# Routed tokens fetched as rows by an indirect transfer and transposed, in place of a 0/1 product

**Profiler page.** How to read it: one execution, slowest core, us unless ns; L and a number is a source line. 1 busy time by engine, 2 the same in 40 slices (tenths; PEclk the granted TensorE clock), 3 DMA queues, 4 the chain that set the end, 5 groups by cost and what they waited for, 6 DMA issues and landing times.

```text
span 790.2 us, 11705 instructions
## 1 busy us (share of the span) xinstructions
PE 733.4 (93%) x4908; PEld 441.7 (56%) x4908; DVE 260.0 (33%) x730; ACT 164.4 (21%) x352; POOL 48.1 (6%) x34
## 2 busy tenths in 40 slices
PE   4999998898899999997999899999999899999996
PEld 2464455446644444434888688866644754444442
DVE  1128775412511111202334754433432521111101
ACT  2012445402011111112423342111111211111111
POOL 0010121000000000000000321102120000000000
PEclk9999999999899999999899999999999999999999
DMA  8969203005079999996005050050054139999911
GB/s 314 319 191 387 96 23 106 1 1 212 2 282 356 325 323 333 346 344 245 2 1 213 1 215 2 28 188 2 2 213 169 45 140 376 346 336 334 335 49 55
DMA packets 74130, 143.30 MB, mean 181 GB/s; under 512 B 13152, under 2 KB 14816, under 8 KB 73952
## 3 DMA queue, kind: packets, MB, share of 16 engines
q1 hardware_dynamic: 74080, 142.57, 51.0%
HBM read 141.52 MB, written 1.05 MB: 180 GB/s over the span
## 4 chain that ended last, share of the span: by engine, by line
PE 80%; DVE 8%; issue 6%; ACT 4%; DMA 1%; POOL 1%; DVEq 0%; POOLq 0%; ACTq 0%
PE bank L584 14%; PE bank L936 11%; PE bank L1714 8%; PE bank L561 8%; PE bank L607 7%; PE bank L569 7%; PE bank L992 4%; PE bank L1058 4%; PE bank L1880 3%; ACT work L1622 1%; PE bank L479 1%; PE bank L947 1%; ACT hT L395 1%; PE bank L461 1%; DVE work L638 1%
## 5 line engine op out<-in xcount | busy, mean ns | idle before, releaser
L584 PE MATMUL bank<-ring,work 128*64 128x512 f32 x512 | 113.4, 595 | 9.1 <-PE bank L607 7.3
L936 PE MATMUL bank<-hT,ring 128*128 128x256 f32 x384 | 92.8, 398 | 2.5 <-DVE work L1266 2.5
L584 PEld LDWEIGHTS bank<-ring,work 128*64 128x64 f32 x512 | 39.4, 137 | 81.7 <-issue 81.7
L936 PEld LDWEIGHTS bank<-hT,ring 128*128 128x128 f32 x384 | 74.5, 198 | 14.9 <-DVE work L1266 3.3
L1714 PE MATMUL bank<-ring,hT 128*128 128x512 f32 (+1 forms) x192 | 78.6, 563 | 1.0 <-ACT hT L401 1.0
L754 DVE TENSOR_TENSOR work<-work,bank 128x256 f32<-128x256 f32 x16 | 6.7, 421 | 198.6 <-ACT work L429 198.6
L561 PEld LDWEIGHTS bank<-work 128*128 128x128 f32 x512 | 58.4, 192 | 14.6 <-issue 11.4
L561 PE MATMUL bank<-work 128*128 128x128 f32 x512 | 61.4, 278 | 2.6 <-DVE work L739 2.6
L607 PE MATMUL bank<-ring,work 128*64 128x512 f32 x256 | 58.5, 598 | 1.4 <-ACT work L431 1.4
L569 PE MATMUL bank<-work 128*128 128x512 f32 x128 | 57.8, 594 | 1.4 <-ACT work L435 1.4
L1714 PEld LDWEIGHTS bank<-ring,hT 128*128 128x128 f32 x192 | 35.6, 190 | 36.8 <-issue 33.7
(11 more groups left out here) (295 smaller groups left out, 814.9 us busy)
## 6 DMA issues: line engine op xcount, KB each, us to landing
ring<-in_w_expert_in SPq DMA_DIRECT2D x32, 2048.0 KB, 10.7
ring<-in_w_expert_out SPq DMA_DIRECT2D x16, 2048.0 KB, 9.6
ring<-in_w_in_odd SPq DMA_DIRECT2D x8, 2048.0 KB, 9.7
ring<-in_w_in_even SPq DMA_DIRECT2D x5, 2048.0 KB, 10.4
ring<-in_w_out_even SPq DMA_DIRECT2D x2, 2048.0 KB, 14.2
ring<-in_w_out_odd SPq DMA_DIRECT2D x2, 2048.0 KB, 8.4
ring<-in_w_in_even SPq DMA_DIRECT2D x1, 1120.0 KB, 6.2
const<-in_tables SPq DMA_DIRECT2D x1, 1102.0 KB, 10.4
```

What stands on the lines that cost most here:

```text
L584: done = pe.matmul(bank[2][halves[e], :], picked[:, kt, halves[e]], by_k(slots[e])[:, kt, :], start=(kt == 0), stop=(kt == KT - 1))
L936: last = pe.matmul(bank[b % 2][:, 0:T], by_k(n % SLOTS)[:, k, p * P:(p + 1) * P], hT[:, k, :], start=(k == 0), stop=(k == KT - 1))
```

**Timings so far.**

| | us |
|---|---|
| median of 3 runs | 792.34 |
| lowest and highest | 790.13, 792.43 |
| the profiled execution | 792.21 |
| its span | 790.2 |
| PE busy | 733.4 |
| VectorE busy | 260.0 |
| ScalarE busy | 164.4 |
| POOL busy | 48.1 |

**Computes.**

```
h = rms_norm(x, gain)
group  = argmax over 4 groups of (h @ w_router_group + b)
e1, e2 = the best two of that group's 4 experts by (h @ w_router_expert + b)
y = sum over e in (e1, e2) of gate_e * ( silu(h @ w_in[e][:, :256]) * (h @ w_in[e][:, 256:]) ) @ w_out[e]
x = x + y
```

**Patch.**

- Normalised x (`xn`) is also stored to DRAM, in a tensor `token_rows` of 256 rows of 4 KB, by a transfer that POOL issues (`fetch_rows`).
- After the ranking, VectorE makes for each token its slot in each of its two experts as a 0/1 matrix (`slot_hot`), and the token's number at the expert's column (`expert_token`); PE multiplies the two into bank 3, which gives for each of the 128 slots of each pair the number of its token. VectorE copies this to `slot_token`, as integers. A slot without a token has number 0, and so fetches row 0.
- POOL fetches for each pair 128 rows from `token_rows` by an indirect transfer into `rows`, a double buffer; it asks for pair p when pair p - 2 has been transposed.
- `gather` becomes `turn_rows`: PE waits for the rows and transposes 8 blocks. `pick` and its VectorE instructions go. The gates' three steps move behind the copy of the token numbers.
- x is loaded in two transfers, one for each tile, and ScalarE waits for each by itself. PE multiplies zeros 24 times before the first transposes and 14 times after them (`warm`). The table WARM gives 12 products of zeros after the ranking in place of 20, and 20 more after the token numbers.
- Some semaphores are merged, and one wait that another covers goes.

```diff
+    token_rows = nc.dram_tensor("token_rows", (T, D), F32, kind="Internal").ap()
...
-        pick, at = cut(at, 2, TT, 2 * CAP)
+        slot_hot, at = cut(at, 2, TT, CAP)
+        expert_token, at = cut(at, 2, TT, NE)
+        rows, at = cut(at, 2, D)
...
+                if first:
+                    eng.wait_ge(S[f"x_landed{t}"], 16)
...
-        WARM = {"ffn norm": 36, "mix norm": 50, "router": 26, "places": 20}
+        WARM = {"ffn norm": 36, "mix norm": 50, "router": 26, "places": 12, "rows": 20}
...
+        def warm(pe, n):
+
+            tile = picked[:, 0, :].bitcast(BF16)
+            for _ in range(n):
+                pe.matmul(bank[7][:, 0:256], tile[:, 0:P], tile, start=True, stop=True)
...
+            pe.wait_ge(S["routed_ready"], 2 * l + 2)
+            for e in range(2):
+                for m in range(2 * TT):
+                    choice, t = divmod(m, TT)
+                    last = pe.matmul(bank[3][e * CAP:(e + 1) * CAP, 0:PAIRS], slot_hot[:, choice, t, :],
+                                     expert_token[:, choice, t, e:NE:2], start=(m == 0), stop=(m == 2 * TT - 1))
+            last.then_inc(S["ranked"], 1)
+            keep_warm(pe, WARM["rows"], 2)
...
-            def gather(p, k):
-
-                pe.wait_ge(S["picks_ready"], l * PAIRS + p + 1)
+            def turn_rows(landed_rows, k):
+
+                pe.wait_ge(S[f"rows_landed{k}"], landed_rows)
                 for g in range(2):
                     for kt in range(4 * g, 4 * g + 4):
-                        for t in range(TT):
-                            last = pe.matmul(bank[g][:, (kt % 4) * P:(kt % 4 + 1) * P], xn[:, t, kt * P:(kt + 1) * P],
-                                             pick[:, k, t, :], start=(t == 0), stop=(t == 1))
-                    last.then_inc(S["gathered"], 1)
+                        last = pe.transpose(bank[g][:, (kt % 4) * P:(kt % 4 + 1) * P], rows[:, k, kt * P:(kt + 1) * P],
+                                            ident)
+                    last.then_inc(S["rows_turned"], 1)
...
-            chain(tt(hot1, hot1, wide(rs[:, 4, :], NE), ALU.mult))
-            chain(tt(hot2, hot2, wide(rs[:, 5, :], NE), ALU.mult))
-            tt(gates[:], hot1, hot2, ALU.add).then_inc(S["gates_ready"], 1)
-            eng.wait_ge(S["gates_ready"], l + 1)
-            eng.wait_ge(S["ranked"], l + 1)
+            eng.wait_ge(S["ranked"], 2 * l + 1)
+            ranks = bank[1][:, 0:2 * NE].rearrange("p (t e) -> p t e", t=TT)
+            hots = rt[:, 3:5, :, :]
+            chain(tt(expert_token, hots, ranks.unsqueeze(1).to_broadcast([P, 2, TT, NE]), ALU.mult))
+            chain(eng.tensor_reduce(slot_of[:], expert_token, AX.X, ALU.max))
+            chain(st(slot_of[:], slot_of[:], -1.0, None, ALU.add))
+            tt(slot_hot.rearrange("p c t s -> p (c t) s"), table("slot").unsqueeze(1).to_broadcast([P, 2 * TT, CAP]),
+               slot_of[:].rearrange("p c t -> p (c t)").unsqueeze(2).to_broadcast([P, 2 * TT, CAP]), ALU.is_equal)
+            tt(expert_token, hots, table("token").unsqueeze(1).unsqueeze(3).to_broadcast([P, 2, TT, NE]),
+               ALU.mult).then_inc(S["routed_ready"], 1)
...
+            eng.wait_ge(S["ranked"], 2 * l + 2)
+            eng.tensor_copy(slot_token[:], bank[3][:, 0:PAIRS]).then_inc(S["router_read"], 1)
+            chain(tt(hot1, hot1, wide(rs[:, 4, :], NE), ALU.mult))
+            chain(tt(hot2, hot2, wide(rs[:, 5, :], NE), ALU.mult))
+            chain(tt(gates[:], hot1, hot2, ALU.add))
...
-                        st(pick[:, k, t, half], slot, at_, None, ALU.is_equal)
...
+        def fetch_rows(pool, l):
+
+            pool.wait_ge(S["scaled"], TT * (nth(l, "ffn") + 1))
+            if l:
+                for k in range(2):
+                    pool.wait_ge(S[f"rows_landed{k}"], 16 * (l * PAIRS // 2))
+            pool.dma_start(token_rows.rearrange("(t p) d -> p t d", p=P), xn).then_inc(S["rows_stored"], 16)
+            pool.wait_ge(S["router_read"], 2 * l + 2)
+            pool.wait_ge(S["rows_stored"], 16 * (l + 1))
+            for p in range(PAIRS):
+                k = p % 2
+                if p >= 2:
+                    pool.wait_ge(S["rows_turned"], l * NE + 2 * (p - 1))
+                    pool.wait_ge(S[f"rows_landed{k}"], 16 * (l * PAIRS // 2 + p // 2))
+                pool.indirect_dma_start(rows[:, k, :], None, token_rows, bass.IndirectOffsetOnAxis(
+                    ap=slot_token[:, p:p + 1], axis=0)).then_inc(S[f"rows_landed{k}"], 16)
...
-            sp.dma_start(x[:], a["x"][0].rearrange("(t p) d -> p t d", p=P)).then_inc(S["x_landed"], 16)
+            for t in range(TT):
+                sp.dma_start(x[:, t, :], a["x"][0, t * P:(t + 1) * P, :]).then_inc(S[f"x_landed{t}"], 16)
...
             root_pool(pool, "ffn0", rstd[:, 0:TT])
+            fetch_rows(pool, 0)
...
+            pe.wait_ge(S["zeroed"], 1)
+            warm(pe, 24)
             pe.wait_ge(S["first_landed"], 16 * N_FIRST)
...
             last.then_inc(S["small_turned"], 1)
+            warm(pe, 14)
             norm_pe(pe, 0, "mix")
```

More of the change, by code:

```diff
@@ L80, in constant_tables @@
     tab["slot"] = np.broadcast_to(np.arange(CAP), (P, CAP))
+    tab["token"] = np.arange(T).reshape(TT, P).T
     tab["chunk_upto"] = (same & (t[:, None] <= t[None, :])).astype(np.float32)
@@ L286, in build @@
         crowd = sb("crowd", [P, 2])
+        slot_token = sb("slot_token", [P, PAIRS], mybir.dt.uint32)
+        slot_of = sb("slot_of", [P, 2, TT])
         crowded = sb("crowded", [P, 1], mybir.dt.int32)
@@ L386, in norm_act @@
         def norm_act(eng, l, f):
-            if (l, f) == (0, "mix"):
-                eng.wait_ge(S["x_landed"], 16)
-            else:
+            first = (l, f) == (0, "mix")
+            if not first:
                 eng.wait_ge(S["x_added"], 2 * TT * nth(l, f))
             for t in range(TT):
+                if first:
+                    eng.wait_ge(S[f"x_landed{t}"], 16)
                 if t:
@@ L487, in moe_pe @@
                               skip_group_check=True)
-            pe.wait_ge(S["logits_read"], l + 1)
+            pe.wait_ge(S["router_read"], 2 * l + 1)
             keep_warm(pe, WARM["router"], 2)
-            pe.wait_ge(S["routed_ready"], l + 1)
+            pe.wait_ge(S["routed_ready"], 2 * l + 1)
             upto = table("upto")
@@ L589, in pair @@
                         pe.wait_ge(S["pair_out_ready"], l * NE + 2 * p)
-                    gather(p + 1, 1 - k)
+                    turn_rows(16 * (l * PAIRS // 2) + 16 * (i + k) + 16, 1 - k)
                 pe.wait_ge(S["pair_act_ready"], l * PAIRS + p + 1)
@@ L615, in routed_only @@
             def routed_only():
-                gather(0, 0)
+                turn_rows(16 * (l * PAIRS // 2) + 16, 0)
                 pair(0, 0, True, False)
@@ L726, in everything @@
                                 eng.wait_ge(S[f"act_turned{t}"], l * NE + n + 1)
-                skip(eng, "picks_ready", PAIRS)
+                skip(eng, "weigh_ready", PAIRS)
                 skip(eng, "picked_ready", NE)
@@ L1579, in _ @@
                 root_pool(pool, "ffn1", rstd[:, 0:TT])
+                fetch_rows(pool, 1)
         @block.scalar
         def _(eng):
-            chain = Chain(eng, S["act_chain"])
             norm_act(eng, 0, "mix")
@@ L1643, in _ @@
             eng.wait_ge(S["gate_arg"], 2)
-            eng.activation(gate_tmp[:], gate_tmp[:], ACT.Exp, scale=-1.0).then_inc(S["gate_exp"], 1)
+            eng.activation(gate_tmp[:], gate_tmp[:], ACT.Exp, scale=-1.0).then_inc(S["gate_act"], 1)
             eng.wait_ge(S["gate_plus1"], 1)
-            eng.activation(logf[:, :, 0, :], gate_tmp[:, :, 24:32], ACT.Ln).then_inc(S["forget_ln"], 1)
+            eng.activation(logf[:, :, 0, :], gate_tmp[:, :, 24:32], ACT.Ln).then_inc(S["gate_act"], 1)
             project_out(3)
@@ L1780, in turn_compressed @@
                 for hk in range(NKV):
-                    last = pe.transpose(bank[3][:, hk * NC:(hk + 1) * NC],
-                                        kcn[:, hk, :, :].rearrange("n a d -> n (a d)"), ident[0:NC, 0:NC])
-                last.then_inc(S["kc_turned"], 1)
+                    pe.transpose(bank[3][:, hk * NC:(hk + 1) * NC],
+                                 kcn[:, hk, :, :].rearrange("n a d -> n (a d)"), ident[0:NC, 0:NC])
                 pe.wait_ge(S["logf_ready"], 2)
@@ L1974, in _ @@
             chain = Chain(eng, S["dve_chain"])
-            eng.memset(hx[:], 0.0).then_inc(S["hx_zeroed"], 1)
+            eng.memset(picked[:, 0, :], 0.0).then_inc(S["zeroed"], 1)
+            eng.memset(hx[:], 0.0).then_inc(S["zeroed"], 1)
             eng.wait_ge(S["small_turned"], 1)
@@ L2042, in gelu_arg @@
                 eng.wait_ge(S["hidden_done"], 1)
-                eng.wait_ge(S["hx_zeroed"], 1)
+                eng.wait_ge(S["zeroed"], 2)
                 chain(eng.tensor_copy(hx[:, :, 0:NCMP],
@@ L2074, in log_forget @@
             def log_forget():
-                eng.wait_ge(S["forget_ln"], 1)
```

(1 more changed line is left out.)

12 lines of the change are left out of this document (6 added, 6 removed).

**Estimate beforehand.** PE's chain was taken as the bound, the weight stream nearly as full. Per layer -19.3 + 4.0 + 2.2 = -13.1, two layers -26.2, start -2.5: 792.2 - 28.7 = 763.5 us, range 752 to 781.

**Outcome.** The kernel now needs 4.2% less time.

The changed kernel takes 757.62 us in the median of 4 runs (754.48 to 764.92), the kernel before beside it 792.38 (790.13 to 794.31). The ratio is 0.9575, with a 95% interval of 0.9502 to 0.9648: faster by 34.8 us. The forecast was 763.5 in a range of 752 to 781. The profiled execution took 757.96, with a span of 756.2, 34.0 less than before.

What follows compares the result with a forecast made beforehand.

Steps and rivals of the forecast that it cites:

- What bounds the kernel: Whole kernel: TensorE busy 93% of the span sets the pace, 18.89 us a pair; the weight stream is nearly as full.
- The pair loop on PE: Routed pairs: 8 transposes replace the 0/1 product, 2.79 us less a pair, 16.1 us each, -19.3 us a layer.
- just hidden: Inside a pair: silu and VectorE's product, 0.88 us after the last in-product, fit under the 0.98 us of transposes.
- The stream: Weight loads plus row fetches in the pair loop: last in-weights land late, +4 us a layer, ends 0 and 11.5.
- the prediction's 768.5: Whole time by the skill's limit of about 358 GB/s per core, with a stall of 6.5 us; the forecast trusted trace rows.
- The way to the first pair: Ranking to first in-products: token numbers, row fetch of 4.5 us and transposes, +2.2 us a layer, ends +0.3 and +4.5.
- The start: Kernel start: x in two halves -1.1 us, warm products giving back 1.7; -2.5 us in all, ends -1 and -3.
- The rival of hidden transfers: Pair loop: extra transfers hidden, PE's 16.1 us the pace to the end, start +0.8; 751.7 us, chance 0.17.
- rival (d): Row fetches hold the transfer engines much longer than their bytes say: slower, 808 us at 6 us each; chance 0.08.

**Why the prediction came out right, point by point.**

**What bounds the kernel: right.** PE's order inside a pair set the pace, and it still does.

**The pair loop on PE: right, to 0.2 us.** 16.1 us a pair was forecast, 16.28 and 16.23 measured; 8 transposes 0.98, measured 1.02. That what stood under the 0/1 product still fits ("just hidden") is nearly so: the first two activation transposes now stand in the chain with 0.35 us for 0.22. With the 0.04 of the eight transposes that is the difference; the gaps between pairs are as before.

**The stream: the mis-sized term.** +4 us a layer was forecast, and 0 was measured: PE never waited for a weight load in the loop. The pitch stays at 16.3 to the end, which the prediction itself named as the sign that the stream had more room. I reasoned with 372 GB/s and with a cycle of 17.6 us for three loads, both from the kernel before. The 20 us behind the 372 were not an undisturbed stretch: their first 10 ran at 356 GB/s, and the longer stretch at 335. With the slots free in time the rate was 396, and 394 in the kernel before with only the transposes changed, which fetches nothing, so it is PE's pace and not the fetches that made the difference. The same 62 us of the kernel before, and of that run:

```profile
236.00:298.00 62.00, 59.90 (x317) 30.69 (x314) 11.69 (x36) 9.58 (x16) 0.00 (x0) 1.00 0.94 335
```

```profile
238.00:300.00 62.00, 59.24 (x258) 23.09 (x258) 12.65 (x44) 11.27 (x18) 0.00 (x0) 1.00 1.04 394
```

396 is close to the best 5 us of the earlier trace rows, which I had taken for one end only. The arithmetic around it held: at 396 GB/s the same count gives 21.3 + 79.4 + 6.6 = 107.3 us after the first pair's start; the last in-weights landed 110.2 after it and were wanted at 112.8. So the margin was 2.6 us in place of a lack of 2.9, and the doubled fetches, which ate it, did stall PE.

The Trainium skill (DMA: Bandwidth & Descriptors, section Bandwidth) gives about 358 GB/s as a core's share with both cores of a pair streaming, and 425 for 16 MB with one. This kernel ran on one core, and its 396 over 62 us lies between the two; the prediction's 768.5 took the share of the first case.

**The way to the first pair: right in size by errors that cancel, and incomplete in kind.** From the end of ranking to the in-products it was 8.3 us, and is 10.0 in layer 0 (204.50 to 214.53): +1.7 for the +2.2 forecast. In layer 1 it was 8.1 and is 9.3: +1.2. The eight small products took 0.91 us, where 1.9 was forecast; against that, in layer 0 the first transposes ran at the lower clock, and from the rows to the in-products it took 2.8 us for 2.1. The fetch took 4.39 us from POOL's issue, 4.5 forecast. Of it POOL's instruction takes 1.03, which leaves 3.36 us. The Trainium skill (DMA: Bandwidth & Descriptors, section Anatomy of one DMA) fits a transfer of this size with an estimate of 3.2 us. The trace agrees if it is counted from the end of POOL's instruction, and lies 1.2 above it counted from the start.

Missing was that PE, with little to do, would fall to the lower clock: 1.7 and 1.3 us more in the first pairs than the 13.4 forecast. The prediction had priced the 0/1 product as time on the path alone; it also held the clock up. The stage ahead of layer 1's first pair grew by 2.9 and not by 1.2, because the router's products ran at a lower clock in this profile (L492, 5.83 us, where the kernel before has 4.15 and most other profiles 3.9 to 4.3).

**The start: -2.5 forecast, -2.2 at the first product.** The warm products were forecast at 1.7 less 0.3 and are worth 1.5. The halves were forecast at 1.1 and are worth 0.35. The step that failed is the sentence that none of the five transfers behind x is waited for: VectorE's copy of the gains, which come with them, stands ahead of the root's argument. The clock of 1.00 in the earlier trace rows is no contradiction to slow transposes: in the trace of the kernel before the first record of the granted clock begins at 15.0 us, in the changed kernel's at 6.5, and the window counts as full speed what has no record. By the next norm only 1.2 us of the gain was left.

**Not forecast at all: 3.2 us at the exit of layer 0's experts**, from the pause that moved behind 11 products. It goes with the number of PE's instructions: the versions with 14 more or 38 fewer products, and that with 34 in place of 20, don't have it. Another 1.5 us came between layer 0 and the router of layer 1, with a better clock in the first projections (48 instructions in 11.83 us for 13.49). That is scatter: four other profiles of the changed kernel with small edits have 13.35 to 13.51 there.

**Sum.** The span moved by -34.0 for -28.7. The stall that didn't come is -8.0, the exit -3.2, the projections -1.5; against them 3.0 for the clock in the first pairs, 1.8 for the pitch, 1.3 at the start, 0.9 for the ways to the first pairs and the end (0.4 is rounding and layer 1's 129.0 us before, for which I took 129.3). The errors have opposite signs, -12.7 against +7.0, so a good part of the closeness of 763.5 to 757.6 is luck: the forecast is 5.9 us off, with one term that is 8.0 off over both layers. The rival of hidden transfers (751.7) was nearer to the mechanism, and failed by the clock. (In rival (d), 6 us a fetch gives 807 by its own terms, not 808; nothing hangs on it.)

**What to carry to other kernels.**

Read a transfer rate from the stretch whose queue is as full as it will be, not from one that the bottleneck engine throttles. When work is taken off TensorE, ask not only how long it was but what it did for the clock until the next long products, and fill that stretch up to the very instruction that matters. Compare stages, not totals, where the totals scatter by more than the effect.

**What the runs showed of the hardware.**

- An indirect fetch of 128 rows of 4 KB: about 1.0 us of POOL to issue, 4.4 us to landing with quiet engines, 7.5 in the stream of weights. Half of the slots are empty and fetch the same row 0; no run fetches only different rows, so whether that costs anything isn't shown.
- One core drew 396 GB/s for 62 us. In the changed kernel SP's issue of two loads then takes mostly 4.6 to 8.8 us, without the six later fetches 1.2 to 3.1 us at 394 GB/s.
- A wait for a load that put PE 2.4 us back cost another 2.7 us in the next 32 products, at a clock that had fallen; of two such waits in layer 1 one cost 1.7 more and the other nothing.
- Work that is thin for PE (8 transposes, then a wait for VectorE's copies) ahead of long products cost 1.4 to 3 us in 19 of 20 first pairs; with 8 products of zeros in between, nothing in 4 of 4.
- PE pauses for 1.6 to 3.05 us behind the exit from a branch, and resumes 2.3 to 2.6 us after a packet of 16 KB starts in the instruction queue. Whether it still runs 12 products meanwhile goes with the number of instructions in its program, by a rule that isn't known.
